# Token tiles, half rows and shifted k-tiles between a block's mixing output and its feed-forward

### What does this kernel compute?

```python
def rms_norm_2(x, g):
    y = xf * lax.rsqrt(jnp.mean(xf * xf, axis=-1, keepdims=True) + EPS)
    return y * g

mix_x = merge_heads(att_x, ret_x, gr_x, w_out[layer])       # ... @ w_out, 1024 x 1024
x_new = x + gt_m * rms_norm_2(mix_x, g_post_mix[layer])
hf = modulate(rms_norm_2(x_new, g_pre_ffn[layer]), sh_f, sc_f)   # h * (1 + scale) + shift
a, b = jnp.split(hf @ w_ffn_in, 2, axis=-1)                 # w_ffn_in: 1024 x 5632
x_new = x_new + gt_f * rms_norm_2((jax.nn.silu(a) * b) @ w_ffn_out, g_post_ffn[layer])
```

### What does the change do?

The last three units of the mixing output run by token tiles, where two did. For tile 0 of the rows, the gated addition and the squares of `h_res` are done in two column halves of 512; so they are for tile 1. The multiplication of tile 1's first panel, the squares of tile 0, tile 1's squares and tile 0's scaling stand in another order on the engines. Tile 0's and tile 1's transposes are separate steps. Of the eight k-tiles, the full-precision shifted copy is made by ScalarE for even k and by VectorE for odd k, into a buffer that holds all eight. Of the coming weight units, one is split during the last units and one between tile 1's addition and its squares, and one after k-tile 5; before, it was two, and one each after k-tiles 3 and 5.

```diff
...
...
@@ -360,32 +361,69 @@
             if k in pull:
                 self.step("pull")
 
-    def pair_last(self):
-
-        a, b = self.subs[-2:]
-        a.pair, b.pair = "first", a
-        for x in (a, b):
+    def group_last(self, n):
+
+        *ahead, last = self.subs[-n:]
+        for x in ahead:
+            x.pair = "first"
+        last.pair = ahead
+        for x in self.subs[-n:]:
+            if n > 2:
+                x.hold = ahead[0].i + LEAD
             if x.last:
                 self.tick(x.panel.ev, "t0_done")
 
-    def mix_rows(self, ends, t, which, mod_sb):
-
-        st = self.step("mix_rows", part=t, summed=ends, which=which, mod_sb=mod_sb)
+    def turn_tile(self, t, xn, ready):
+
+        for j, b in enumerate(("s0", "s1", "tp", "o")):
+            st = self.step("rows_turn", xn=xn, ready=ready, part=t, q=j)
+            if t == 0:
+                st.free[b] = self.busy.get(b)
+            else:
+                self.tick(st, "rt_ps")
+                self.turned[j] = st
+            st.bank = b
+
+    def take(self, k, key, scale, bias, both):
+
+        st = self.step("rows_take", q=k, key=key, scale=scale, bias=bias, both=both)
+        turned = self.turned[k % 4]
+        st.on["rt_ps"], st.bank = turned.on["rt_ps"], turned.bank
+        self.tick(st, "rt_hi", "rt_lo")
+        st.ready_cols = self.count["mcol_done"]
+        self.busy[st.bank] = ("rt_lo", st.on["rt_lo"])
+        self.src[key] = st.on["rt_lo"], KT
+
+    def mix_rows(self, ends, t, which, mod_sb, beside=None):
+
+        st = Step("mix_rows", part=t, summed=ends, which=which, mod_sb=mod_sb)
+        st.apart = beside is not None
+        if st.apart:
+            self.step("mix_first", first=st)
+            beside[0]()
+        else:
+            self.steps.append(st)
         for x in ends:
             self.tick(st, "sq_ready", "v_evac")
             self.busy[("acc", x.acc)] = ("v_evac", st.on["v_evac"])
         self.tick(st, "ms_ready", "rstd_ready")
         self.uses(st, "scr", "sq_ready")
+        if st.apart:
+            self.step("mix_squares", first=st)
+            beside[1]()
+            self.steps.append(st)
         return st
 
-    def mix_add(self, rows):
+    def mix_add(self, rows, halves=1):
         st = self.step("mix_add", part=rows.part, first=rows)
-        self.tick(st, "post_done")
+        st.halves = halves
+        self.tick(st, *["post_done"] * halves)
         return st
 
     def row_stat(self, part, src, *waits):
+
         st = self.step("row_stat", part=part, src=src, waits=waits)
-        self.tick(st, "sq_ready", "ms_ready", "rstd_ready")
+        self.tick(st, *["sq_ready"] * len(waits), "ms_ready", "rstd_ready")
         self.uses(st, "scr", "sq_ready")
         return st
 
@@ -799,21 +837,30 @@
         pl.parts(o.panel, 6, 8)
     assert set(pl.chunks) == set(range(10))
     pl.tile_ready = {}
-    pl.pair_last()
+    pl.group_last(3)
     rows, add, stat, scaled = {}, {}, {}, {}
+
+    def row_stat(t):
+        n = add[t].on["post_done"]
+        stat[t] = pl.row_stat(t, "h", ("post_done", n - 1), ("post_done", n))
+
+    def scale(t):
+        scaled[t] = pl.row_scale(stat[t], "gates")
+
     rows[0] = pl.mix_rows(outs, 0, 0, pl.count["gate_sb"])
-    add[0] = pl.mix_add(rows[0])
-    rows[1] = pl.mix_rows(outs, 1, 0, pl.count["gate_sb"])
-    if stop == 3:
-        pl.mix_add(rows[1])
-        pl.step("store")
-        return finish(pl)
-    stat[0] = pl.row_stat(0, "h", ("post_done", add[0].on["post_done"]))
-    add[1] = pl.mix_add(rows[1])
-    scaled[0] = pl.row_scale(stat[0], "gates")
-    stat[1] = pl.row_stat(1, "h", ("post_done", add[1].on["post_done"]))
-    scaled[1] = pl.row_scale(stat[1], "gates")
-    pl.transposed_by_k("gates", [scaled[t] for t in range(NT)], "x", "ffn_A", "ffn_B", pull=(3, 5))
+    add[0] = pl.mix_add(rows[0], halves=2)
+    rows[1] = pl.mix_rows(outs, 1, 0, pl.count["gate_sb"], beside=(lambda: row_stat(0), lambda: scale(0)))
+    pl.turn_tile(0, "gates", scaled[0])
+    add[1] = pl.mix_add(rows[1], halves=2)
+    pl.step("pull")
+    row_stat(1)
+    scale(1)
+    pl.turn_tile(1, "gates", scaled[1])
+    pl.fresh = 2
+    for k in range(KT):
+        pl.take(k, "x", "ffn_A", "ffn_B", k % 2 == 0)
+        if k == 5:
+            pl.step("pull")
     pl.load("post_ffn", after=pl.count["o_ps"])
     m = pl.mod(pl.mod(pl.pos + 8, 10), 11)
     pl.gate_row(m + 3, 10)
@@ -826,7 +873,7 @@
     outs = []
     for c in range(2):
         outs.append(pl.panel("w_ffn_out", c * CW, CW, "y", ("mix", "end")[c], kts=FFN // P, c=c, which=1, mod_sb=4))
-    pl.pair_last()
+    pl.group_last(2)
     for t in range(NT):
         pl.mix_add(pl.mix_rows(outs[1:], t, 1, 4))
     pl.step("store")
@@ -949,7 +996,10 @@
             made += 1
     for st in pl.steps:
         if st.kind == "sub":
-            while made <= st.sub.i + LEAD - (st.sub.pair not in (None, "first") or st.tile == 0) and made < n:
+            upto = st.sub.i + LEAD - (st.sub.pair not in (None, "first") or st.tile == 0)
+            if st.sub.hold is not None:
+                upto = min(upto, st.sub.hold)
+            while made <= upto and made < n:
                 split()
         if st.kind == "pull":
             split()
@@ -1093,6 +1143,7 @@
         sfb = pbuf[:, 0:512].rearrange("p (h d) -> p h d", h=8)
         qfbT = gflat[:, 2048:2560].rearrange("p (h t) -> p h t", h=2)
         am = gflat[:, 3072:4096].rearrange("p (s n) -> p s n", s=2)
+        shifted = gflat[:, 2048:4096].rearrange("p (k t) -> p k t", t=T)
         ret = g0[:, 0:1024].rearrange("p (t n) -> p t n", t=NT)
         lat_k, lat_v = (g0[:, 1024 + 256 * i:1280 + 256 * i].rearrange("p (t d) -> p t d", t=NT) for i in (0, 1))
         ctx_k, ctx_v = (g0[:, 1536 + 256 * i:1792 + 256 * i].rearrange("p (t d) -> p t d", t=NT) for i in (0, 1))
...
@@ -1287,6 +1339,16 @@
                         wait(st.ready[k // 4])
                     tr(bank_of(("s0", "s1", "tp", "o")[k % 4])[:, k // 4, 0:P], rows_of[st.xn][:, 0, k * P:(k + 1) * P], ident)
 
+            def rows_turn(st):
+                wait(st.free.get(st.bank))
+                ts = slice(st.part * P, (st.part + 1) * P)
+                for i in range(2):
+                    k = st.q + 4 * i
+                    wait(st.ready[i])
+                    last = tr(bank_of(st.bank)[:, i, ts], rows_of[st.xn][:, st.part, k * P:(k + 1) * P], ident)
+                if st.part == 1:
+                    last.then_inc(S["rt_ps"], 1)
+
             def rows_T1(st):
                 for i in range(2):
                     k = st.q + 4 * i
...
@@ -1638,8 +1700,30 @@
                     wait(("rt_lo", st.on["rt_lo"] - 4))
                 f(scr[:, k % 4 * T:k % 4 * T + T], x, ACT.Identity, scale=a, bias=b).then_inc(S["rt_hi"], 1)
 
+            def rows_take(st):
+                k = st.q
+                a, b = (scale_cols(x)[:, k:k + 1] for x in (st.scale, st.bias))
+                x = bank_of(st.bank)[:, k // 4, :]
+                wait(("rt_ps", st.on["rt_ps"]))
+                wait(("mcol_done", st.ready_cols))
+                if k >= 4:
+                    wait(("rt_lo", st.on["rt_lo"] - 4))
+                ins = f(xhi[:, k, :], x, ACT.Identity, scale=a, bias=b)
+                if st.both:
+                    ins = f(shifted[:, k, :], x, ACT.Identity, scale=a, bias=b)
+                ins.then_inc(S["rt_hi"], 1)
+
+            def mix_squares(st):
+                squares(st.first)
+
             def mix_rows(st):
+                if not st.apart:
+                    squares(st)
+
+            def squares(st):
                 for i, x in enumerate(st.summed):
+                    if st.apart and i == 0:
+                        wait(("v_evac", st.on["v_evac"] - 1))
                     if st.part == 0:
                         wait(("t0_done", x.on["t0_done"]))
                         wait(st.free["scr"])
@@ -1650,10 +1734,13 @@
                       accum_out=mixsq[:, x.c, st.part:st.part + 1]).then_inc(S["sq_ready"], 1)
 
             def row_stat(st):
-                for pair in st.waits:
+                wait(st.free["scr"])
+                n = len(st.waits)
+                for i, pair in enumerate(st.waits):
                     wait(pair)
-                wait(st.free["scr"])
-                f(scr[:, :], rows_of[st.src][:, st.part, :], ACT.Square, accum_out=stat(st, 0)[:, 0:1]).then_inc(S["sq_ready"], 1)
+                    c = slice(i * D // n, (i + 1) * D // n)
+                    f(scr[:, c], rows_of[st.src][:, st.part, c], ACT.Square, accum_out=stat(st, 0)[:, i:i + 1])\
+                        .then_inc(S["sq_ready"], 1)
 
             def row_scale(st):
                 for c in st.act:
...
@@ -2412,19 +2499,46 @@
                     if x.c == 1:
                         stt(stat(st, 1)[:, 0:1], mixsq[:, 1, t:t + 1], 1.0 / D, stat(st, 0)[:, 0:1], ALU.mult, ALU.add)\
                             .then_inc(S["ms_ready"], 1)
```

(49 more changed lines are left out.)

### What did one profiled run look like?

The page is one execution under the profiler, slowest core; times in us unless marked ns, Lnnn a source line. Parts: engine busy times, 40 slices in busy tenths (PEclk is TensorE's granted clock), DMA queues, the critical chain, the costliest instruction groups (busy, mean ns, idle before and its releaser), DMA issues.

```text
span 926.6 us, 13845 instructions
## 1 busy us (share of the span) xinstructions
PE 892.4 (96%) x5096; PEld 750.7 (81%) x5096; DVE 695.2 (75%) x1086; ACT 512.5 (55%) x896; POOL 84.5 (9%) x81
## 2 busy tenths in 40 slices
PE   6999999999999999999999999998999699999997
PEld 5798878899788788988889787875777588888885
DVE  5779989879777568788898765878757678876653
ACT  5565564655545555555677546556644755555441
POOL 0301221100001102112211000100000100000000
PEclk9999999999999999999999999999999899999999
DMA  9654634645664765778767564453223468966651
GB/s 324 224 165 140 247 131 159 244 144 190 236 234 157 232 182 198 234 236 278 247 224 264 195 192 148 137 170 91 91 92 115 149 189 249 285 197 186 198 160 46
DMA packets 102789, 175.61 MB, mean 190 GB/s; under 512 B 7166, under 2 KB 32195, under 8 KB 102723
## 3 DMA queue, kind: packets, MB, share of 16 engines
q1 hardware_dynamic: 99856, 167.27, 55.3%
q0 software_dynamic: 2560, 7.31, 2.3%
q10 hardware_dynamic: 306, 0.14, 0.1%
HBM read 173.61 MB, written 1.06 MB: 189 GB/s over the span
## 4 chain that ended last, share of the span: by engine, by line
PE 74%; DVE 15%; ACT 5%; issue 3%; POOL 1%; DMA 1%; ACTq 0%; DVEq 0%; POOLq 0%
PE acc L1196 13%; PE acc L1198 13%; PE acc L1197 13%; PE acc L1257 9%; DVE wlo L1966 5%; PE acc L1258 4%; PE acc L1207 4%; PE acc L1209 4%; PE acc L1208 4%; ACT whi L1580 2%; POOL small L2512 1%; DVE macc L2216 1%; PE tp L1336 1%; PE spsum L1323 1%; DVE g L2022 1%
## 5 line engine op out<-in xcount | busy, mean ns | idle before, releaser
L1966 DVE TENSOR_TENSOR wlo<-raw,whi 128x1024 fp32r<-128x1024 f32 (+2 forms) x274 | 325.2, 1194 | 109.9 <-ACT whi L1580 109.0
L1580 ACT CAST whi<-raw 128x1024 fp32r<-128x1024 f32 (+2 forms) x274 | 278.2, 1026 | 104.8 <-PE acc L1198 60.1
L1196 PE MATMUL acc<-whi,xx 128*128 128x512 f32 (+1 forms) x352 | 143.3, 407 | 2.6 <-DVE wlo L1966 1.4
L1198 PE MATMUL acc<-whi,xx 128*128 128x512 f32 (+1 forms) x352 | 136.2, 387 | 0.0
L1197 PE MATMUL acc<-wlo,xx 128*128 128x512 f32 (+1 forms) x352 | 135.6, 385 | 0.0
L1257 PE MATMUL acc<-xx,whi 128*128 128x512 f32 x352 | 125.9, 402 | 2.1 <-DVE xx L2442 2.1
L1207 PE MATMUL acc<-xx,whi 128*128 128x256 f32 x384 | 113.0, 294 | 0.0
L1209 PE MATMUL acc<-xx,whi 128*128 128x256 f32 x384 | 108.6, 283 | 0.0
L1208 PE MATMUL acc<-xx,wlo 128*128 128x256 f32 x384 | 108.5, 283 | 0.0
L2512 POOL TENSOR_TENSOR small<-small,half_neg 128x8 f32<-128x8 f32 (+4 forms) x31 | 51.3, 1654 | 553.8 <-DVE small L1927 294.5
L1258 PE MATMUL acc<-xx,wlo 128*128 128x256 f32 x352 | 99.1, 281 | 0.0
(11 more groups left out here) (393 smaller groups left out, 1406.5 us busy)
## 6 DMA issues: line engine op xcount, KB each, us to landing
raw<-in_e_w_in SPq DMA_DIRECT2D x56, 512.0 KB, 5.6
raw<-in_o_w_in SPq DMA_DIRECT2D x56, 512.0 KB, 5.6
raw<-in_w_mod SPq DMA_DIRECT2D x48, 512.0 KB, 4.3
raw<-in_w_ffn_in SPq DMA_DIRECT2D x44, 512.0 KB, 4.9
raw<-in_w_in SPq DMA_DIRECT2D x28, 512.0 KB, 3.7
raw<-in_w_ffn_out SPq DMA_DIRECT2D x22, 512.0 KB, 4.5
raw<-in_e_w_out SPq DMA_DIRECT2D x16, 512.0 KB, 7.0
raw<-in_o_w_out SPq DMA_DIRECT2D x16, 512.0 KB, 4.3
```

Of the source, the lines that this page charges most:

```text
L1196: mm(o, hi, whi[:, slot, k, 0:pan.ncols], start=a, stop=False)
L1198: last = mm(o, lo, whi[:, slot, k, 0:pan.ncols], start=False, stop=z)
L1580: nc.scalar.copy(slab(whi, s.i % SPLIT_SLOTS, 0, s.nk, n), slab(raw, s.raw.i % RAW_SLOTS, s.koff, s.nk, n)).then_inc(S["hi_ready"], 1)
L1966: tt(slab(wlo, slot, 0, s.nk, n), slab(raw, s.raw.i % RAW_SLOTS, s.koff, s.nk, n), slab(whi, slot, 0, s.nk, n).bitcast(F32), ALU.subtract) ...
```

### What were the times without the change?

| what | value |
|---|---|
| median of three runs | 927.53 us (927.48 to 927.7) |
| profiled execution | 928.4 us, span 926.6 us |
| PE busy | 892.4 us, 96% of the span |
| DVE busy | 695.2 us, 75% |
| ACT busy | 512.5 us, 55% |
| POOL busy | 84.5 us, 9% |

### What was predicted before the run?

The prediction took TensorE as the bound behind a hole between mixing output and feed-forward; 0.5 us from the rows plus 1.8 us from the k-tiles gave 2.3 us, hence 925.2 us, range 923.6 to 926.9 us.

### Faster or slower?

Change in run time: -0.32%.

The changed kernel took 924.31 us (median of six runs, 923.49 to 925.15), the kernel before, beside it, 927.50 us (926.65 to 927.7). The ratio is 0.9968 with a 95% interval of 0.9958 to 0.9978: the change makes the kernel 3.2 us faster, between 2.0 and 3.9 us. The profiled execution took 924.61 us with a span of 922.8 us; the one before had a span of 926.6 us.

What follows compares the result with a forecast made beforehand.

Steps and rivals of the forecast that it cites:

- The hole reaches the end: Behind the hole TensorE is the bound, busy for all of 20.7 us, so what the hole loses should reach the end.
- The k-tiles: From the first feed-forward product, ScalarE sheds work, TensorE then limits; two units end near 738.3 instead of 740.6 us: 1.8 us.
- Three steps inside this term: ScalarE's 8.30 us hold sixteen shifts and two casts; one cast moves ahead; k-tile 7 comes about 3.3 us earlier.
- How long TensorE stays at the low clock: Product pairs between the k-tiles take 0.64 us at the low clock, 0.35 us once it rises near 734.5 us.
- The rows: Ahead of the first feed-forward product, the path goes over tile 1; its scaling comes at about 728.3, not 728.82 us: 0.5 us.
- What the forecast said of tile 0: Its mixing output ends 1.36 us earlier, its power takes 0.56 instead of 1.55 us, its rows come some 3 us earlier.
- The forecast way to a slower kernel: Low clock for all eight k-tiles and a later weight split holding TensorE 1 us more: 929.1 us; chance of slower 0.07.

### Why was the prediction right, and where its sizes were off?

The forecast was 925.2 us with a gain of 2.3 us; measured were 924.31 us and 3.2 us, of which 2.71 us can be traced to the changed stretch. The gain is a shorter hole in TensorE's work between the mixing output and a steady feed-forward. Its main cause lies on ScalarE, which made TensorE wait for the eight k-tiles: relieved of four of their sixteen shifts and of one weight cast between them, it let the stretch from the first feed-forward product to the third weight unit shrink from 8.99 to 7.10 us, by 1.89 us. The other 0.82 us were won ahead of the first product, where the rows of the two token tiles are normalized.

**The hole reaches the end.** The forecast said that TensorE is the bound behind the hole, so that a gain there is kept. From the third feed-forward unit to the end it was 185.87 us before and 185.84 us after, and six variants of the changed kernel lay between 185.83 and 185.90 us. This was right.

**The k-tiles, 1.8 us forecast, 1.89 us measured.** The forecast was that ScalarE, busy all the time there, sheds four shifts of 0.45 us to VectorE and one weight cast of 1.1 us to an earlier place, and that TensorE then limits. TensorE was busy for all of the 7.10 us after the change. With all shifts back on ScalarE this stretch took 8.04 us, with ScalarE busy for all of it; with the weight split alone put back between the k-tiles it took 7.91 us; with both back it took 8.99 us, as before the change. Both parts were needed, and together they are the whole.

Three steps inside this term did not hold, though its sum, worked out from TensorE's pace, did not rest on their sizes. The eighteen operations of ScalarE in the 8.30 us that the forecast read were fifteen shifts and three casts, the third just begun, and not sixteen and two. The cast did not go to an earlier place: the second feed-forward unit's split went from the last mixing products into the rows, the third unit's from behind k-tile 3 to behind k-tile 5, and the fourth's from behind k-tile 5 to behind k-tile 7, where the k-tiles no longer wait for it. And k-tile 7 was to come 3.3 us earlier, 2.9 us of it by what ScalarE sheds. Measured from the last mixing product, its subtraction ended at 17.46 us before and at 14.56 us after, 2.90 us earlier, of which the rows' part is 0.82 us. ScalarE's last shift did end 2.75 us sooner after the first feed-forward product (4.90 instead of 7.65 us), but k-tile 7 is now shifted on VectorE, which was itself busy for 5.85 us of the 6.04 us up to there.

How long TensorE stays at the low clock was met, but partly by luck. The forecast had the clock rise near 734.5 us, 3.3 us behind a first product at 731.2 us; the first wide product at the full pace came 3.2 us behind the first product (733.09 against 729.86 us). In three variants with the same k-tile code it came 1.3, 2.6 and 3.3 us behind it, and the stretch took 6.90, 6.90 and 7.18 us. TensorE alone is not the limit either: in the first of them, with two units of the mixing output by token tiles instead of three, TensorE waited for k-tiles again, for 0.19 us.

**The rows, 0.5 us forecast, 0.82 us measured.** This is the term that was mis-sized. What the forecast said of tile 0 held: tile 0's last squares of the mixing output started 1.36 us earlier against the last product (2.68 us ahead of it before, 4.04 us after), its power took 0.56 us instead of 1.55 us, and its scaling came 3.81 - 0.68 = 3.13 us earlier. For tile 1, the forecast counted a scaling at 728.3 instead of 728.82 us, that is 0.5 us earlier, without the terms of that count. Measured from the last product, it came 5.61 us after it instead of 6.42 us, 0.81 us earlier. Tile 1's addition starts no earlier (2.14 us after the last product, 2.09 us before the change), but its squares start after 2.98 us instead of 4.44 us: before, ScalarE did tile 0's scaling first, which had waited for the slow power, and now they can also start on the first half of the addition (0.71 us instead of 1.28 us after its start). Of these 1.46 us, 0.6 us is lost again: 0.2 us because the squares in halves take longer, and most of the rest to the weight split that now stands on VectorE ahead of tile 1's mean. With that split put back behind k-tile 3, tile 1's scaling came 0.36 us sooner still.

**Which part of the change makes the rows' gain.** The halves have a small share: with additions and squares over whole rows again, the stretch ahead of the first feed-forward product was 0.21 us longer. Running three units of the mixing output by token tiles and the new order of tile 0's and tile 1's steps on the engines carry the rest, and only together. With two units by tiles instead of three, tile 1's last squares of the mixing output waited behind tile 0's squares and started 1.79 us after the last product instead of 0.43 us, and the stretch grew by 1.35 us to 9.87 us; with the old order and three units, tile 0's squares waited behind tile 1's, and the stretch grew by 1.73 us to 10.25 us. Both are longer than the 9.34 us of before the change. Part of that is the weight split, which stood in the rows in both: it costs 0.36 us in the changed kernel's order, and in the old order its cast held ScalarE for 0.94 us ahead of tile 1's squares. Without it, an estimate from these numbers is 9.5 and 9.3 us, so neither of the two would have won anything clear without the other; that was not run.

**The rest of the measured 3.2 us.** The two profiled spans differ by 3.8 us, 1.04 us of it in the first 44 us, where both kernels do the same. From there to the last mixing product both took 678.0 us. In the profiles of six variants the opening ended anywhere from 42.86 to 43.90 us, and 31 executions of the kernel before spread from 925.16 to 928.07 us; so the opening is taken for a difference between executions. The timed gains of the six variants support this: they lie from 0.75 us below to 0.50 us above what their two stretches give, to both sides. What causes the difference was not looked into. The forecast had no term for it, and the interval of the measured gain, 2.0 to 3.9 us, holds the 2.7 us as well as the forecast 2.3 us. The forecast way to a slower kernel, a clock that stays low for all eight k-tiles and a later weight split that holds TensorE, did not come: the clock rose after five of sixteen pairs of products, and no weight split held TensorE.

### What carries over to other kernels?

Where two tiles pass through the same engines one after the other, an earlier first tile helps only if the engines' order lets it go first, and a new order helps only if the first tile is early enough not to hold the second: change both, or neither. Work kept out of a full engine's stretch (here one weight split, 1.1 us on ScalarE and 1.2 us on VectorE) is not free where it lands; look for a wait there that it fits into. Here 0.4 of the 0.8 us that it saved came back as a new wait. Measure such parts from mark to mark on the engine that bounds the kernel: the totals of single executions differed by 1 us or more in their opening alone, while stretches with the same code repeated within 0.3 us.

### What did the runs show of the hardware?

The power on GpSimd took 0.56 us beside VectorE's multiplication from PSUM (line 2507, one operand in SBUF; the power at 718.25 us of the changed kernel), and as much with VectorE idle (721.42 us), but 1.55 us beside the addition of 1024 columns, which reads two tensors from SBUF, and 1.03 us beside the addition in two halves. The Trainium skill, SBUF — State Buffer, section "Who interferes with whom", says that a VectorE instruction with two SBUF inputs contends with a GpSimd instruction that reads SBUF, and that the order of issue decides which of the two is blocked. The traces agree with it: both slow powers started behind an addition, the one at 724.63 us ended 0.41 us after the whole addition (726.18 against 725.77 us), and the one that met an addition in halves 0.45 us after its first half (724.46 against 723.30 + 0.71 = 724.01 us).

TensorE's clock came back at different times ahead of the same products. Between the first feed-forward product and the third unit, between two and six pairs of wide and narrow products ran at 0.64 us before the pace went to 0.35 us. The first wide product at the full pace came from 1.3 us (two units by tiles, granted clock 0.92 in the stretch) to 3.9 us (all shifts on ScalarE, 0.77) after the first product. Among the four kernels whose code in this stretch is the same, its length differed by up to 0.3 us (6.90 to 7.18 us). What decides the moment is not shown.

Splitting cost little: the addition in two halves took 1.42 us against 1.28 us whole, and the squares of the sum of one tile 1.35 us in the chain of waits against 1.16 us before the change.
